# A hybrid decoder step: RMS-norm factors from Ln and Exp on ScalarE, where they came from a square root and a reciprocal

### What does this kernel compute?

```python
def rmsnorm(x, w):
    xf = x.astype(jnp.float32)
    y = xf * lax.rsqrt(jnp.mean(xf * xf, axis=-1, keepdims=True) + EPS)
    return (y * w.astype(jnp.float32)).astype(x.dtype)

# in token_mixers
o_gla = rmsnorm(o, gla_norm_w) * silu(g)                # per head, 128 values
y = rmsnorm(y * silu(z), ssd_norm_w)                    # 512 values
# in layer, and behind it
h = h + token_mixers(rmsnorm(h, norm1_w), ...)          # norm 0
h = h + peer(rmsnorm(h, norm2_w), ...)                  # norm 2
y = rmsnorm(h, final_norm_w)                            # final norm
```

### Which lines change?

Each pair of square root and reciprocal becomes `exp(-0.5 * ln(mean + eps))`, both steps on ScalarE, the second in place behind a wait on the first. VectorE's reciprocals of these five norms go; its waits, and those of TensorE, GpSimd and the store queue, now look at ScalarE's semaphores. The small activation that stands ahead of the final norm becomes an Ln too.

```diff
@@ -571,7 +571,7 @@
 
             sp.wait_ge(own_step, 5)
             for k in range(KT):
-                sp.wait_ge(normed, norm_base[3] + k + 2)
+                sp.wait_ge(normed, norm_base[3] + k + 1)
                 sp.dma_start(o["yT"][:, k, :], xn[:, k, :]).then_inc(stored, 16)
             sp.wait_ge(stored, MIXERS_STORED + 16 * KT)
 
@@ -776,7 +776,7 @@
             pe.wait_ge(o_copied, TILES)
             pe.wait_ge(xc_ready, 6)
             turn_tokens(0)
-            pe.wait_ge(gvar_step, 2)
+            pe.wait_ge(gvar_step, 1)
             pe.wait_ge(proj_act, N_FEAT)
             pe.wait_ge(s_updated, CHUNKS)
             for hh in range(GH):
@@ -1112,13 +1112,17 @@
                         then(k)
                 norm_roots(m)
 
+            def inverse_root(out, total, n):
+
+                link(act.activation(out, total, ACT.Ln, scale=1.0 / n, bias=eps[0:out.shape[0], :]))
+                return act.activation(out, out, ACT.Exp, scale=-0.5)
+
             def norm_roots(m):
 
                 n = norm_src[m][1]
                 act.wait_ge(sq_used, norm_base[m] + n)
                 for y in range(2):
-                    act.activation(sq[:, 0, y * HALF:(y + 1) * HALF], bank[4 + y][:, 0:HALF], ACT.Sqrt,
-                                   scale=1.0 / (n * P), bias=eps).then_inc(root_ready, 1)
+                    inverse_root(sq[:, 0, y * HALF:(y + 1) * HALF], bank[4 + y][:, 0:HALF], n * P).then_inc(root_ready, 1)
 
             def from_pair(n, dst, func=ACT.Copy, scale=1.0, half=HALF):
                 act.wait_ge(proj_done, n + 1)
@@ -1202,8 +1206,7 @@
                     for f in after[i]:
                         conv_out(f)
             act.wait_ge(gsum_done, 1)
-            act.activation(sq[0:ROWS, 0, 0:P], bank[4][0:ROWS, 0:P], ACT.Sqrt, scale=1.0 / DV, bias=eps[0:ROWS, :]
-                           ).then_inc(gvar_step, 1)
+            inverse_root(sq[0:ROWS, 0, 0:P], bank[4][0:ROWS, 0:P], DV).then_inc(gvar_step, 1)
 
             def copy_tokens(i):
                 act.wait_ge(tr_done, i + 1)
@@ -1394,7 +1397,7 @@
                 split_v(n)
                 split_w(n)
             dense, own = slice(0, META + TA), slice(META + TA, T)
-            act.activation(gstat[:, 0, 0:1], gstat[:, 1, 0:1], ACT.Sqrt)
+            act.activation(gstat[:, 0, 0:1], ones[:, 0:1], ACT.Ln)
             for k in range(KT):
                 if k == 5:
                     act.wait_ge(peer_added, 2)
@@ -1402,11 +1405,11 @@
                 act.wait_ge(dense_added, k + 1)
                 act.activation(squares[:, k, dense], h[:, k, dense], ACT.Square).then_inc(sq_ready, 1)
             act.wait_ge(own_step, 3)
-            act.activation(sq[:, 0, own], bank[5][:, 0:TBK], ACT.Sqrt, scale=1.0 / D, bias=eps).then_inc(root_ready, 1)
+            inverse_root(sq[:, 0, own], bank[5][:, 0:TBK], D).then_inc(root_ready, 1)
             for k in range(KT):
                 if k == 4:
                     act.wait_ge(sq_used, norm_base[3] + KT - 1)
-                    act.activation(sq[:, 0, dense], bank[4][:, 0:META + TA], ACT.Sqrt, scale=1.0 / D, bias=eps).then_inc(root_ready, 1)
+                    inverse_root(sq[:, 0, dense], bank[4][:, 0:META + TA], D).then_inc(root_ready, 1)
                 act.activation(xn[:, k, own], h[:, k, own], ACT.Copy, scale=pp("final")[:, k:k + 1]).then_inc(own_weighted, 1)
 
 
@@ -1420,10 +1423,7 @@
                 dve.wait_ge(chain, linked[0])
 
             def root(m):
-                for y in range(2):
-                    dve.wait_ge(root_ready, 2 * m + y + 1)
-                    rstd = sq[:, 0, y * HALF:(y + 1) * HALF]
-                    link(dve.reciprocal(rstd, rstd))
+                dve.wait_ge(root_ready, 2 * m + 2)
 
             def norm(m):
                 src = norm_src[m][0]
@@ -1594,9 +1594,7 @@
             for step in range(CONV):
                 conv_step(CT - 1, step)
 
-            dve.wait_ge(gvar_step, 1)
-            dve.reciprocal(sq[0:ROWS, 0, 0:P], sq[0:ROWS, 0, 0:P]).then_inc(gvar_step, 1)
-            dve.wait_ge(gvar_step, 3)
+            dve.wait_ge(gvar_step, 2)
             for hh in range(GH):
                 dve.scalar_tensor_tensor(mix[:, hh, 0:512], mix[:, hh, 0:512], pp("gla_w"), bank[hh][:, :], ALU.mult,
                                          ALU.mult).then_inc(g_normed, 1)
@@ -1913,10 +1911,7 @@
                         dve.wait_ge(turned_b, y + 1)
                         dve.tensor_tensor(h[:, 4 * y:4 * y + 4, META + TA:T], h[:, 4 * y:4 * y + 4, META + TA:T],
                                           bank[6 + y][:, :].rearrange("p (k t) -> p k t", k=4), ALU.add).then_inc(peer_added, 1)
-            dve.wait_ge(root_ready, 2 * 3 + 1)
-            dve.reciprocal(sq[:, 0, META + TA:T], sq[:, 0, META + TA:T]).then_inc(normed, 1)
             dve.wait_ge(root_ready, 2 * 3 + 2)
-            link(dve.reciprocal(sq[:, 0, dense], sq[:, 0, dense]))
             dve.wait_ge(dense_added, KT)
             for k in range(KT):
                 dve.scalar_tensor_tensor(xn[:, k, dense], h[:, k, dense], pp("final")[:, k:k + 1], sq[:, 0, dense],
@@ -2030,7 +2025,7 @@
             pool.tensor_tensor(squares[:, 0:4, own], squares[:, 0:4, own], squares[:, 4:8, own], ALU.add).then_inc(own_step, 1)
             pool.wait_ge(own_step, 1)
             pool.tensor_tensor(squares[:, 0:2, own], squares[:, 0:2, own], squares[:, 2:4, own], ALU.add).then_inc(own_step, 1)
-            pool.wait_ge(normed, norm_base[3] + 1)
+            pool.wait_ge(root_ready, 2 * 3 + 1)
             for k in (0, 4):
                 pool.wait_ge(own_weighted, k + 4)
                 pool.tensor_tensor(xn[:, k:k + 4, own], xn[:, k:k + 4, own], bc(sq[:, 0, own], 1, 4), ALU.mult).then_inc(own_step, 1)
```

### What does the profiler show before the change?

The page is one execution under the profiler, slowest core; times in us unless marked ns, Lnnn a source line. Parts: engine busy times, 40 slices in busy tenths (PEclk is TensorE's granted clock), DMA queues, the critical chain, the costliest instruction groups (busy, mean ns, idle before and its releaser), DMA issues.

```text
span 1986.9 us, 28697 instructions
## 1 busy us (share of the span) xinstructions
PE 1960.3 (99%) x10881; PEld 1758.4 (89%) x10881; DVE 1226.0 (62%) x2271; ACT 638.6 (32%) x943; POOL 1109.4 (56%) x697
## 2 busy tenths in 40 slices
PE   8999999999999999999999999999999999999997
PEld 4688778878999999999999999999999999999996
DVE  4544455667997887788244341115677777777776
ACT  3333113233323232323223333223333333333333
POOL 0213210132368778888888888866566666666311
PEclk9999998899999999999999999999999999999999
DMA  4594113033345555565555556778999999999981
GB/s 154 158 344 154 43 32 80 1 123 114 109 122 126 131 119 132 119 134 129 132 131 119 123 126 162 171 195 284 315 331 321 329 326 326 326 325 330 327 275 50
DMA packets 237285, 365.16 MB, mean 184 GB/s; under 512 B 87777, under 2 KB 178418, under 8 KB 236530
## 3 DMA queue, kind: packets, MB, share of 16 engines
q1 hardware_dynamic: 163570, 294.37, 44.5%
q0 software_dynamic: 72448, 67.41, 16.3%
q10 hardware_dynamic: 1152, 1.84, 0.3%
HBM read 290.15 MB, written 73.38 MB: 183 GB/s over the span
## 4 chain that ended last, share of the span: by engine, by line
PE 96%; DVE 3%; ACT 1%; issue 0%; DMA 0%; SPq 0%; DVEq 0%; ACTq 0%
PE bank L983 31%; PE bank L1070 31%; PE bank L610 9%; PE bank L992 9%; PE bank L927 2%; PE bank L898 1%; PE bank L853 1%; PE bank L628 1%; PE bank L736 1%; PE bank L708 1%; PE bank L752 1%; PE bank L974 1%; PE bank L841 1%; PE bank L1027 1%; PE bank L621 0%; PE bank L830 0%
## 5 line engine op out<-in xcount | busy, mean ns | idle before, releaser
L1988 POOL DMA_INDIRECT gates_scratch<-gate_val,gate_at x384 | 643.5, 1676 | 138.5 <-issue 115.6
L1070 PE MATMUL bank<-W,vsp 128*128 128x448 f32 x3072 | 623.0, 365 | 0.0
L1070 PEld LDWEIGHTS bank<-W,vsp 128*128 128x128 f32 x3072 | 576.8, 188 | 45.6
L983 PE MATMUL bank<-xh,usp 128*128 128x448 f32 x2048 | 593.7, 366 | 0.0
L983 PEld LDWEIGHTS bank<-xh,usp 128*128 128x128 f32 x2048 | 384.7, 188 | 30.5 <-issue 0.2
L983 PE MATMUL bank<-xl,usp 128*128 128x448 f32 x1024 | 374.0, 365 | 0.0
L1744 DVE TENSOR_TENSOR usp<-ring,usp 128x1024 fp32r<-128x1024 f32 x120 | 144.6, 1221 | 328.9 <-ACT usp L1287 328.6
L1854 DVE TENSOR_TENSOR vsp<-ring,vsp 128x1024 fp32r<-128x1024 f32 x128 | 157.0, 1227 | 180.0 <-ACT vsp L1374 180.0
L2007 POOL DMA_INDIRECT picked<-in_v,row_index x128 | 149.3, 1167 | 185.8 <-DVE acc L1873 162.7
L2014 POOL DMA_INDIRECT hid_b<-own_hidden_scratch,hid_index x128 | 189.3, 1479 | 59.0 <-issue 38.7
L983 PEld LDWEIGHTS bank<-xl,usp 128*128 128x128 f32 x1024 | 192.5, 188 | 14.3
(11 more groups left out here) (305 smaller groups left out, 2043.1 us busy)
## 6 DMA issues: line engine op xcount, KB each, us to landing
ring<-in_u SPq DMA_DIRECT2D x128, 512.0 KB, 3.4
ring<-in_v SPq DMA_DIRECT2D x128, 512.0 KB, 5.4
hidden_scratch<-gl SPq DMA_DIRECT2D x128, 224.0 KB, 1.9
xn<-hidden_scratch SPq DMA_DIRECT2D x128, 224.0 KB, 5.8
G<-gates_scratch SPq DMA_DIRECT2D x120, 224.0 KB, 4.8
gates_scratch<-zero SPq DMA_DIRECT2D x32, 768.0 KB, 8.7
ring<-in_wproj SPq DMA_DIRECT2D x36, 512.0 KB, 4.0
own_hidden_scratch<-glo SPq DMA_DIRECT2D x64, 128.0 KB, 1.7
```

The lines of the kernel that those rows point to most:

```text
L983: mm = pe.matmul(bank[b][:, 0:TA], w, src[:, k, 0:TA], start=(k == 0 and w is hi and src is xh), stop=(k == KT - 1 and w is lo))
L1070: mm = pe.matmul(bank[(k + 4) % 8][:, 0:TA], w, W[:, n % 4, z, :], start=(n == 0 and w is hi and z == 0), stop=(n == NE - 1 and w is lo))
L1988: pool.indirect_dma_start(gates_flat, bass.IndirectOffsetOnAxis(ap=gate_at[0:r, i, x:x + 1], axis=0), gate_val[0:r, i, hh, x - hh * TOPK:x ...
```

### What were the times without the change?

| | before |
|---|---|
| median of 3 runs | 1990.21 us (1988.98 to 1990.23) |
| profiled execution: span | 1986.9 us |
| PE busy | 1960.3 us (99%) |
| DVE busy | 1226.0 us (62%) |
| ACT busy | 638.6 us (32%) |
| POOL busy | 1109.4 us (56%) |
| mean granted TensorE clock | 0.992 |
| the eight output stores | 2.43 MB, at 371 to 418 GB/s while they run |

### What did the forecast say?

TensorE is busy for 99% of the span, so norms cost only where it or the closing stores wait for factors. Losses of 0.65 + 2.1 + 3.1 = 5.9 us gave 1996.0 us, range 1992.8 to 1998.2.

### What happened to the run time?

The kernel needs nearly the same time, 0.34% more.

| | before | after |
|---|---|---|
| median | 1990.18 us (6 runs, 1987.49 to 1991.74) | 1996.87 us (6 runs, 1994.95 to 1997.21) |
| ratio, 95% interval | | 1.0034 (1.0023 to 1.0045) |
| span of the profiled execution | 1986.9 us | 1995.0 us |
| DVE / ACT busy | 1226.0 / 638.6 us | 1210.2 / 659.0 us |

What follows compares the result with a forecast made beforehand.

Steps and rivals of the forecast that it cites:

- The step from the table loads of the kernel before: Inside every inverse root: ScalarE loads a table at each switch between Ln and Exp, 1.28 us each, as elsewhere in this kernel.
- The GLA norm: Per-head norm: a load of 1.28 and an Exp of about 0.36 replace a 0.94 us reciprocal; result about 0.65 us later.
- Norm 2: Norm ahead of the expert mixer: later start, four activations and three loads, 5.9 us, plus a late copy; about 2.1 us lost.
- a late copy on ScalarE: Behind the norm ahead of the expert mixer: the copy ScalarE makes next follows late too, within the about 2.1 us lost.
- The end: Final norm: dense factor about 1.4 us later, ScalarE's last copies and GpSimd's product behind it; stores and end 3.1 us later.
- The two norms said to have slack: First norm and SSD norm: slack of a microsecond or more behind them, so no time lost there.
- the sum as the whole of the difference: Whole kernel: the three losses, 0.65 + 2.1 + 3.1 = 5.9 us, make up all of the slowdown.
- The way to the other side: Inverse roots: one table serves Ln and Exp, mixer norm and dense factor each about 2.4 us earlier, about 1985 us; faster 0.06.

### Why the prediction held, and what its sum left out

**The main cause.** The new inverse root is slower because ScalarE loads a table ahead of every Exp and again ahead of the next Ln, 1.28 us each, and three of the five norms are waited for. The second pass over the data and its wait are not the cause: with exactly the same activations, but Ln and Exp served from one table set that holds both, the kernel took 1984.05 us, 6 us less than before (ratio 0.9972, 0.9962 to 0.9982), where the change as made took 1996.87 (1.0034, 1.0023 to 1.0045). Of the 12.8 us between these two, 9.7 stand in the traces where a factor is waited for: 1.3 at the GLA norm, 4.6 at norm 2 (the one ahead of the expert mixer) and 3.8 at the end. The kernel with one set had all its table loads placed by hand, 38 in place of 55, and none of the other stretches of its trace is shorter than the shortest of its kind with the default loads.

**The step from the table loads of the kernel before.** The forecast took it that Ln and Exp would each need a load, because the kernel already loaded at each switch between them. They did: 17 loads in nine inverse roots, each 1.283 us. The Trainium skill, in "ScalarE: Activation LUTs", section "Table sets: the hidden batching unit", says that one set has both functions, and that ln then exp needs one load. As the loads were placed by default, the trace does not agree; with that set loaded by hand it does: no load stands between the four activations of norm 2. The same page of the Trainium skill, under "What ACT_TABLE_LOAD costs", counts a drain of about 1.38 us beside the load of 1.28, about 2.66 us for each switch. The trace differs, and the measurement decides: from the end of norm 2's first Ln at 458.85 to the start of the Exp at 460.16 are 1.31 us, load included.

**The GLA norm**, put at 0.65 us: from its sums to the factor's first use the trace has 6.30 us against 5.65, which is 0.65. The forecast's own terms (a load of 1.28 and an Exp of 0.36 for a reciprocal of 0.94) add up to 0.70; the Exp took 0.31.

**Norm 2**, put at 2.1 us: the first copy behind it starts 8.65 us after the last sum, against 6.71, so 1.94: the first root starts 0.64 later after the sums, and roots and factors take 5.85 us against 4.58. The 0.2 us that the forecast put on top for a late copy on ScalarE did not come: the copy that is waited for (xh) starts 0.82 us after VectorE's product, 0.80 before the change. With the two halves done as Ln, Ln, Exp, Exp (this kernel took 1993.06 us) it is 5.80, less than before: two loads decide whether this norm loses or gains.

**The end**, put at 3.1 us: the first store starts 9.54 us after the start of the own root (the root for the last 128 tokens), against 6.50, so 3.04, although the dense factor (that of the other 464 tokens) comes only 1.33 us later. The chain is as forecast: stores behind GpSimd's product, the product behind ScalarE's weighting copies, the copies behind the dense Exp. With the last four copies moved to idle VectorE the first store came 1.72 us earlier and the kernel took 1993.41 us; with the final norm put back to square root and reciprocal, 3.05 us earlier, and the kernel took 1993.33 us. All later output time moves along: from the first store to the end it is 8 us in each of the six traces.

**The two norms said to have slack.** The SSD norm's factor ended at 417.0 us and VectorE first used it at 419.18, so 2.2 us were left. For norm 0 the forecast of "a microsecond or more" was right by little: the factor came 1.27 us later in relation to its sums (5.85 us against 4.58), TensorE's next step was then released by the product behind it, and its start moved by 0.01 us. All the slack was used up.

**The step that missed: the sum as the whole of the difference.** The three terms measure 0.65 + 1.94 + 3.04 = 5.6 us; the medians differ by 6.7 and the two profiled spans by 8.1. The spans' rest is known by place. 1.93 us lie ahead of norm 0's last sum, where nothing but the name of the loaded table differs. The sums stand there behind TensorE's first product, before and then after:

```profile
5.46 9.55 PE L621 MATMUL bank<-mix,small 128*40 128x296 f32 x32 [5.46 <-DVE mix L1455]
```

```profile
6.00 10.93 PE L621 MATMUL bank<-mix,small 128*40 128x296 f32 x32 [6.00 <-DVE mix L1455]
```

It began 0.54 us later, as the input landed later, and took 1.38 us longer: TensorE's weight loads for it first came 0.49 us apart and then 0.25, from 8.4 us on before and from 11.8 us on after. Neither is work of the norms: over six traces the stretch took from 16.04 to 17.97 us, 16.52 in another kernel with the same inverse root. Another 0.57 lie between the GLA norm and the SSD norm, where the granted TensorE clock falls, at other moments in each run. The windows of that stretch, before and then after (PE's clock is the third number from the end, as a share of 2.4 GHz; 1.2 GHz is 0.5):

```profile
315.00:336.00 21.00, 18.90 (x123) 16.53 (x122) 11.88 (x25) 8.47 (x17) 0.00 (x0) 0.76 0.72 179
336.00:380.00 44.00, 43.05 (x328) 36.28 (x328) 37.81 (x64) 20.54 (x64) 13.06 (x10) 1.00 0.00 1
380.00:404.00 24.00, 24.00 (x114) 21.41 (x114) 7.92 (x18) 4.23 (x8) 0.00 (x0) 0.72 0.26 92
```

```profile
315.00:336.00 21.00, 17.84 (x128) 15.52 (x128) 12.13 (x27) 11.09 (x22) 0.00 (x0) 0.84 0.76 188
336.00:380.00 44.00, 43.04 (x330) 36.97 (x329) 36.20 (x61) 20.54 (x64) 13.06 (x10) 0.96 0.01 1
380.00:404.00 24.00, 24.00 (x115) 21.37 (x114) 8.27 (x20) 2.83 (x6) 0.00 (x0) 0.72 0.13 44
```

The spans differ by more than the medians because the profiled execution of the kernel before was a short one: its span of 1986.9 us and the 1.9 us by which time and span differ in the changed kernel give 1988.8 us, an estimate, 1.4 below its median.

Whether the 1.1 us between 5.6 and the medians' 6.7 belong to the change, by way of the clock, or to chance stays open: it is inside the interval. The kernel before alone moves by more, together with its granted clock: in 30 runs, the three at 0.994 took 1987.20 to 1987.80 us, the 25 at 0.992 took 1988.78 to 1990.90, and the two at 0.991 took 1991.71 and 1992.17. It is as open for the kernel with one table set, whose stretches gain 0.64 + 2.69 + 0.76 = 4.1 us on the kernel before while its median gains 6.1: its nine runs had 0.993 to 0.994, where 27 of those 30 had 0.992 or less. Between kernels this compares only roughly, as the mean takes in the idle end (0.71 from 1971 us on, before). What sets that clock was not tried.

**The way to the other side** was priced at about 1985 us, by 2.4 us at norm 2 and 2.4 at the dense factor. The kernel that took it measured 1984.05, but not by those terms: the dense factor came 2.5 us earlier and the first store only 0.76, as GpSimd's product, no longer the factor, then held it; the GLA norm, left out of that price, gave 0.64, and 2 us more stand in no stretch that waits for a norm. So 1984.05 lies near the priced 1985 in part by luck.

### What carries over to other kernels?

Before a reciprocal is traded for a second activation, look in the trace for a table load between the two functions wherever the kernel already switches between them: here an Ln and an Exp of 0.5 us each beat a root of 0.5 and a reciprocal of 2.0 us by far, and lost as soon as loads of 1.28 us stood between them. If one table set serves both functions, load it by name and check in the timeline that no load is left between them; if none does, run all pieces through the first function and then all through the second. At the kernel's end follow the chain to the first store: what counted was not how late the factor came, but which work of the same engine stood behind it.

### What did the runs show of the hardware that was not expected?

- A switch of table costs 1.31 us from the end of one activation to the start of the next, of which 1.283 are the load.
- The first 16 us are not the same in all runs: norm 0's last sum started from 16.04 to 17.97 us after the start, over six traces, with up to 1.9 us between kernels whose work there is the same. The first product's 32 matmuls took 9.55 to 10.93 us of it: the matmuls ran at half their later pace until 8.4 us in the shortest case and until 11.8 in the longest, though the profile's rows give the granted clock as 1.00 in both. What sets the moment was not tried.
- The granted clock of TensorE falls in a stretch that keeps it busy throughout: 0.72 in 380 to 404 us, with 24.00 of 24.00 us busy, before and after alike, so a part of it runs at 1.2 GHz and not at 2.4. What sets the moment of the fall was not tried.
